# Output scaling of one head group moved from ScalarE to VectorE, and the transposes of the output stage reordered

## What was changed

The scaling of the HGRN2 output by its factor leaves ACT (four 128x64 activations per tile) and becomes one 128x256 multiply of DVE with a broadcast factor; it stands behind the first two `masked_hg` of the round. On PE, `turn_keys` becomes the end of `turn_hg`; `turn_mixed` of a tile moves from the end of the round to the start of the next, directly ahead of the matmuls that read it; `turn_own` moves behind `weigh` and `weights`; the matmuls handed out become 3, 5, 4, 4 instead of 3, 5, 3, 2, 3.

```diff
@@ PE
                 turn(("x", t), [...])
-
-            def turn_keys(t):
-
-                x = hg.raw[:, t % 2]
                 turn(("keys", t), [x[:, 6 * GW:6 * GW + P], x[:, 6 * GW + P:7 * GW]], GW)
...
                     turn_hg(0)
-                    turn_keys(0)
                 if m == REST_END + 2:
                     turn_hg(1)
-                    turn_keys(1)
...
+                if n >= 2:
+                    turn_mixed(n - 2)
                 fill(3)
                 if 2 <= n <= NT:
                     weights(n - 1, 0)
                 fill(5)
-                if n >= 2:
-                    turn_own(n - 2)
                 if 1 <= n <= NT:
                     weigh(n - 1, 0)
                     weights(n - 1, 1)
-                fill(3)
+                if n >= 2:
+                    turn_own(n - 2)
+                fill(4)
                 if n + 1 < NT:
                     turn_hg(n + 1)
-                fill(2)
-                if n + 1 < NT:
-                    turn_keys(n + 1)
                 if l + 1 < DEPTH and n == NT + 1:
                     turn_x(0, l + 1)
                     turn_x(1, l + 1)
-                fill(3)
+                fill(4)
                 if 1 <= n <= NT:
-                    turn_mixed(n - 1)
                     weigh(n - 1, 1)
@@ ACT
-            def scaled(t):
-
-                b, u = t % 2, l * NT + t
-                act.wait_ge(hg.r_ready, u + 1)
-                if t >= 2:
-                    act.wait_ge(bank_turned, TURNS[l, "own", t - 2] + 1)
-                for h in range(HEADS):
-                    at = slice(h * HD, (h + 1) * HD)
-                    last = nc.scalar.activation(hg.out_t[:, b, at], hg.o_c[:, b, at], ACT.Copy, scale=hg.st[:, b, 3, h:h + 1])
-                last.then_inc(hg.out_ready, 1)
...
                     norm_stats(hg, n - 2)
-                    scaled(n - 2)
@@ DVE
+            def scaled_hg(t):
+                b, u = t % 2, l * NT + t
+                dve.wait_ge(hg.r_ready, u + 1)
+                dve.wait_ge(hg.gated, u + 1)
+                if t >= 2:
+                    dve.wait_ge(bank_turned, TURNS[l, "own", t - 2] + 1)
+                nc.vector.tensor_tensor(heads_of(hg.out_t[:, b]), heads_of(hg.o_c[:, b]),
+                                        hg.st[:, b, 3].unsqueeze(2).broadcast_to([P, HEADS, HD]), ALU.mult
+                                        ).then_inc(hg.out_ready, 1)
...
                     masked_hg(n - 1, 0)
                     masked_hg(n - 1, 1)
+                if n >= 2:
+                    scaled_hg(n - 2)
                 if 1 <= n < NT:
                     for lv in range(1, 4):
                         level_hg(n, lv)
```

## The computation

```python
def hgrn2_branch(q, z_f, z_b, v, lb, s0_f, s0_b):
    ...
    o = o_f + o_b[:, ::-1]
    o = o * lax.rsqrt(jnp.mean(o * o, axis=-1, keepdims=True) + EPS)
    return o, jnp.stack([s_f, s_b], axis=1)

def finish(x, outs, gates, w_out, g_post, gate_mod):
    ...
    mixed = jnp.concatenate(
        [(o.astype(x.dtype) * jax.nn.silu(g)).reshape(bsz, slen, GROUP_W) for o, g in zip(outs, gates)], axis=-1)
    return x + gate_mod * rmsnorm(mixed @ w_out, g_post)
```

## Baseline

| | before |
|---|---|
| time, median of 3 runs | 4049.32 us (4048.11 to 4049.61) |
| time of the profiled execution | 4049.32 us |
| span of the profiled execution | 4047.5 us |
| PE busy | 3811.5 us (94%) |
| DVE busy | 2390.4 us (59%) |
| ACT busy | 1238.8 us (31%) |
| POOL busy | 572.8 us (14%) |

### Profiler output for the unedited kernel

How to read it: one execution, slowest core, us unless ns; L and a number is a source line. 1 busy time by engine, 2 the same in 40 slices (tenths; PEclk the granted TensorE clock), 3 DMA queues, 4 the chain that set the end, 5 groups by cost and what they waited for, 6 DMA issues and landing times. The chain is left out here.

```text
span 4047.5 us, 63655 instructions
## 1 busy us (share of the span) xinstructions
PE 3811.5 (94%) x24448; PEld 2067.5 (51%) x24448; DVE 2390.4 (59%) x4802; ACT 1238.8 (31%) x3545; POOL 572.8 (14%) x870
## 2 busy tenths in 40 slices
PE   5999999999998998899999999999999989979998
PEld 3544555545554455555554445554555445555554
DVE  3223345423666888899932333552256678879996
ACT  2401223223331122354553022332333212225444
POOL 2000000100000255101000000001000004531100
PEclk7999999999999998899999999999999999979999
DMA  7432121132222334323332021113222233342322
GB/s 235 127 133 97 57 69 50 59 103 71 88 78 92 117 104 142 111 95 117 118 117 91 39 96 50 69 43 121 69 80 78 76 105 113 108 143 102 115 98 70
DMA packets 247773, 388.92 MB, mean 96 GB/s; under 512 B 42736, under 2 KB 163440, under 8 KB 247344
## 3 DMA queue, kind: packets, MB, share of 16 engines
q1 hardware_dynamic: 207504, 262.55, 20.8%
q0 software_dynamic: 39968, 122.30, 8.3%
HBM read 264.42 MB, written 122.25 MB: 96 GB/s over the span
## 5 line engine op out<-in xcount | busy, mean ns | idle before, releaser
L1161 PE MATMUL ps<-w_sb,hT 128*128 128x512 f32 x4608 | 2202.1, 611 | 3.7 <-ACT hT L1650 2.4
L1161 PEld LDWEIGHTS ps<-w_sb,hT 128*128 128x128 f32 x4608 | 815.2, 192 | 767.7 <-issue 728.8
L1515 PE MATMUL ps<-wo_sb,mT 128*128 128x512 f32 x1152 | 537.4, 606 | 3.4 <-ACT mT L1818 3.4
L979 POOL DMA_DIRECT2D projected<-row_t x252 | 138.5, 550 | 2479.2 <-DVE row_t L2042 1076.4
L2039 DVE RECIPROCAL e_t<-e_t 128x256 f32<-128x256 f32 (+1 forms) x180 | 430.7, 2393 | 6.2
L1515 PEld LDWEIGHTS ps<-wo_sb,mT 128*128 128x128 f32 x1152 | 206.9, 191 | 208.9 <-issue 197.9
L2037 DVE TENSOR_SCALAR e_t<-e_t 128x256 f32<-128x256 f32 (+1 forms) x180 | 70.9, 394 | 238.8 <-ACT row_t L1668 207.8
L1662 ACT ACTIVATE row_t<-ps 128x512 f32<-128x512 f32 x108 | 64.5, 597 | 392.3 <-PE ps L1161 349.8
L2139 DVE TENSOR_REDUCE nei_st<-ps 128x2 f32<-128x512 f32 x72 | 49.8, 691 | 209.2 <-PE ps L1270 209.2
L2172 DVE COPY win_pT<-ps 128x512 f32<-128x512 f32 x64 | 44.3, 692 | 213.5 <-PE ps L1279 213.5
L2172 DVE COPY nei_pT<-ps 128x512 f32<-128x512 f32 x64 | 44.3, 692 | 207.8 <-PE ps L1279 207.8
(11 more groups left out here) (243 smaller groups left out, 5422.6 us busy)
## 6 DMA issues: line engine op xcount, KB each, us to landing
projected<-row_t POOLq DMA_DIRECT2D x288, 256.0 KB, 2.7
w_sb<-in_w_in SPq DMA_DIRECT2D x14, 2048.0 KB, 9.2
wa<-in_w_ada SPq DMA_DIRECT2D x16, 1536.0 KB, 7.9
hg_raw<-projected SPq DMA_DIRECT2D x72, 256.0 KB, 4.9
out_streams<-y_t POOLq DMA_DIRECT2D x36, 512.0 KB, 4.1
hg_braw<-projected SPq DMA_DIRECT2D x108, 128.0 KB, 2.4
hg_raw<-projected SPq DMA_DIRECT2D x36, 384.0 KB, 5.1
mx_t<-mixed SPq DMA_DIRECT2D x36, 384.0 KB, 4.5
```

Of the source, the lines that this page charges most:

```text
L979: pool.dma_start(rows[tok(t), g * GRP:(g + 1) * GRP], row_t[:, p.slot]).then_inc(row_stored[p.slot], 16)
L1161: mm = nc.tensor.matmul(ps[:, p.bank, :], hT[:, k, t * P:(t + 1) * P], w_sb[:, g % 2, k, :], start=(k == 0), stop=(k == KC - 1))
L1515: mm = nc.tensor.matmul(ps[:, 6 + g, :], mT[:, t % 2, k, :], wo_sb[:, k, g * GRP:(g + 1) * GRP], start=(k == 0), stop=(k == KC - 1))
```

## On the chip

New time over old: 1.0086, so slower.

The changed kernel takes 4084.66 us (median of 4 runs, 4082.23 to 4086.58) against 4049.47 us (4 runs, 4048.11 to 4052.03): 35.2 us longer, ratio 1.0086 with a 95% interval of 1.0073 to 1.0099. The profiled execution took 4087.09 us, its span is 4085.3 us.

The account below looks back on a forecast made before the run. The prediction took DVE to bound the last stage's rounds, PE close behind; 0.42 us over 2 x 16 rounds (13 us) plus 4 us at the layer ends made 17 us, so 4066 us, range 4057 to 4079.

Parts of the forecast that it names:

- the direction: Whole kernel: the change makes it slower, 17 us in sum, to 4066 us; chance of slower 0.88.
- the term of the multiply: DVE, last stage of both layers: one added 128x256 multiply lengthens a DVE-bound round by 0.35 us, to about 23.45 us.
- relieving ACT buys nothing: Last stage: ACT loses four scalings per tile, but is busy only 11.62 of 23.10 us, so no time is gained.
- PE's round: PE, last stage: 21.76 us of work, 0.32 us for a bank and twice 0.69 us idle make 23.46 us.
- each exposed copy: PE, after turn_mixed and turn_own: waiting for ACT's copy leaves PE idle 0.69 us each time.
- which engine limits: Last stage: DVE and PE come to nearly the same round, 0.35 us longer; 0.42 us taken since they wait on one another.
- the forecast's 13 us: Full rounds of the last stage: 0.42 us more in each of 2 x 16 rounds makes 13 us.
- the start and the ends of a layer: Last stage: only the last two rounds differ from full rounds, PE paying copies openly, about 2 us per layer, 4 in all.
- The last round: Layer's end: in the last two rounds PE alone sets the pace; three times 0.69 us, about 2 us per layer.
- The other side: DVE's first hg_q shortens by the multiply's cost, PE's copies fit its 1.02 us wait: near 4050 us; within 0.2%: 0.08, faster: 0.04.

## Afterwards

### Why the prediction was wrong in size, and where it was right

**The main cause.** The 35.2 us come from the new order on PE, not from the multiply on DVE. Each half of the output projection now stands directly behind the transposes that feed it, so PE stops twice per round until ACT has copied the block from PSUM to `mT`. With the new order alone, and the scaling left on ACT, the kernel took 4083.95 us; with the whole change 4084.66 us; the kernel before, run beside the kernels with parts of the change, 4050.77 us. With the multiply alone it took 4061.07 us, and with the whole change, but both copies run under other work of PE, 4061.18 us. So the multiply by itself costs about 10 us and the order alone about 33 us, and the two do not add: the round takes the time of the slower engine, 23.43 us for DVE with the multiply, 23.85 us for PE with the new order, against 23.10 us before.

**Right: the direction, and the term of the multiply.** It was said that DVE sets the pace before, that relieving ACT buys nothing, and that a multiply of 0.42 us adds 0.35 us to a DVE-bound round. With the scaling alone moved the round went from 23.10 to 23.42 us.

**Wrong: PE's round, sized from an idle gap.** This is the step that failed. The forecast gave each exposed copy 0.69 us, the idle time in front of the one place where the kernel before already waited so. That idle time was repeated exactly, 0.69 us twice per round. But it is not the whole cost. Where other work follows, it starts 0.44 or 0.53 us after the first of four transposes. Where PE must wait for their result, ACT's copy starts only 0.69 us after the first transpose, so a tail of 0.16 to 0.25 us is exposed too, and transposes, copy (0.61 us) and restart (0.04 us) together take 1.34 us. So an exposed copy costs 0.81 to 0.90 us. The forecast had 21.76 us of work, 0.32 us for a bank and twice 0.69 us, 23.46 us; the round measured 23.85 us, and 0.33 of the missing 0.39 us are what the two copies cost beyond their idle time (1.71 us less 1.38 us). The profile counts the exposed tails as work: PE's busy time rose from 21.76 to 22.16 us per round, though its instructions are the same.

The Trainium skill, page "TensorE: Matmul & The Clock Gate", section "Step-by-step: what each phase is for", says that the drain of a matmul overlaps the next one and that an isolated matmul can't hide it. The trace agrees for these transposes: without a wait behind them the next work started 0.44 us after the first of four, while ACT could start on their result only after 0.69 us.

**Wrong: which engine limits.** By the forecast both engines came to nearly the same round, and 0.42 us was taken. As PE's round was put 0.39 us too short, there was no tie: PE's round is 0.42 us longer than DVE's, the 1.02 us in which it had waited for `hg_p` are used up, and DVE, which had no wait in a round, waits 0.33 us in each. Rounds are measured here from one gate multiply of DVE (the HGRN2 output times its gate, once per tile) to the next. Over the 14 full rounds of a layer that follow its start the loss is 10.0 us in the first layer and 10.1 in the second: 20 us over 28 rounds, where 0.42 us each would have made 12 (the forecast's 13 us counted 32 rounds).

**Wrong: the start and the ends of a layer.** Between the first and the third gate multiply of a layer (from 1658.7 and 3628.5 us in the kernel before) the stage starts up, and there 48.3 and 48.2 us became 51.5 and 51.2 us: 6 us in all, where the forecast had counted two ordinary rounds of 0.42 us each per layer. Nearly all of it lies in the first of the two rounds, and two things meet in it. In the kernel before, `turn_mixed` of the first tile (the transposes of the first half) stood where PE waited 2.77 and 2.89 us for DVE and ACT in any case; behind that wait it cost time. And PE's granted clock rose from the lower to the higher of its two levels (1.2 and 2.4 GHz) 5.6 and 4.9 us after the first gate multiply instead of 2.4 and 2.2; the wait of PE ahead of it had been 3.37 and 3.71 us long. The first round went from 22.6 and 22.5 us at a mean granted clock of 0.95 (share of full speed) to 25.5 and 25.2 us at 0.89 and 0.90. With the new order alone it took 23.9 us in the layer where its clock was 0.95, and 25.4 us in the one where it was 0.89, so about half of the growth comes with the clock. Why the clock rose later is not shown. With both copies covered the two rounds were back at 48.1 and 48.4 us.

The last round, forecast with the rest of a layer's end at 2 us, grew by 2.4 to 2.5 us, and what comes behind the last gate multiply by a further 0.5 us in the first layer (to the start of the second half of its last projection) and 1.5 in the second: about 7 us instead of 4. Not all of this is the copies: with both covered, the last round still took 17.9 and 18.1 us, against 16.4 and 16.5 before; the rest stays open.

Rounds, start and ends make 33 us. They are read from the two profiled executions, whose spans lie 37.8 us apart (the medians 35.2). The other 4.7 us arose outside this stage: the profiled execution reached the first gate multiply 6.7 us later than before (it was as late at the stage's first matmuls on `hg_p`, at 1650.1 instead of 1643.4 us), and made up 2 us on the way to the second layer. They are not assigned to the change, which leaves the code ahead of the stage as it was; the traces of the six kernels reach that point between 1655.4 and 1665.4 us.

**The other side did not happen.** It was held possible that DVE's first `hg_q` of a round, 2.01 us long against 0.42 us elsewhere, would get shorter. It took 2.00 us again, and again a multiply and an addition of POOL ran inside it:

```profile
3843.20 0.59 POOL L1094 DMA_DIRECT2D out_streams<-y_t  x1 [21.36 <-DVE y_t L2379]
3843.82 0.74 POOL L1087 TENSOR_TENSOR hg_kd<-hg_ed,hg_raw 128x256 f32<-128x256 f32 x1
3844.50 0.72 POOL L1089 TENSOR_TENSOR hg_ks<-hg_xT 128x256 f32<-128x256 f32 x1
```

They start after a store (the first row above) that waits for DVE's last work on `y_t`, so they move along with DVE's round and meet the same instruction. In the first round of a layer, where POOL runs nothing beside it, DVE's first `hg_q` took 0.47 us in both kernels. The Trainium skill, page "SBUF — State Buffer", section "SBUF: two separate sides", says that a POOL instruction that reads SBUF and a DVE instruction with two SBUF inputs hold a shared pair of ports in turn, and that the other blocks. The trace fits that, with 2.00 us beside POOL's work against 0.42 to 0.47 us without it, but no run here took POOL's two instructions out of a full round.

### What to carry to other kernels

A step from PE to ACT and back that is paid openly cost more here (0.81 to 0.90 us) than the idle gap in the trace (0.69 us): take the time from the start of the producing instructions to the start of the consuming one (1.34 us here), less what the producers cost when other work follows them (0.44 to 0.53 us). When two engines are within 2% of each other, compute the round of each with its own terms to the end and take the larger; an error of 0.4 us in one changed which of them limits. Keep the transposes one piece of independent work ahead of their use: moving `turn_mixed` and `turn_own` each in front of another block of PE gave back about 23 us (4084.66 to 4061.18 us).

### What the runs showed that was not expected

The order of PE alone cost as much as the whole change (4083.95 and 4084.66 us), so DVE took on 0.41 us more work per round at no cost: its wait for PE fell from 0.63 to 0.33 us. Putting back only one of the two exposed copies brought the round to 23.43 us, the same as with both covered within 0.03 us; in the full rounds the second copy cost nothing that shows. The two kernels took 4068.16 and 4061.18 us, and their runs overlap. In the profiled executions the two start rounds of the layers are 3 us longer with one copy left (49.3 and 50.2 us against 48.1 and 48.4); the rest of the 7 us is not assigned.
